# Two output units in turns at each k tile, sigmoids before a convolution tap, and square sums before a row maximum

**Profiler page.** One profiled execution on the slowest core, in us unless ns is written; L12 is line 12 of the kernel. 1 busy time (PEld: TensorE's weight loads), 2 busy tenths in 40 slices (PEclk: granted clock), 3 DMA queues, 4 the chain that ended last, 5 costly groups with the idle time before them and its releaser, 6 DMA issues.

```text
span 2826.9 us, 45588 instructions
## 1 busy us (share of the span) xinstructions
PE 2796.2 (99%) x16386; PEld 2393.3 (85%) x16386; DVE 1661.1 (59%) x2703; ACT 1345.6 (48%) x2076; POOL 1569.7 (56%) x872
## 2 busy tenths in 40 slices
PE   8999999999999999999999999999999999999999
PEld 6998877899889998888999886665688888799987
DVE  6777148677616774135777416579788464467730
ACT  5554256555525554243555334557444444455531
POOL 5775445677546775443777443158633373377743
PEclk9999999999999999999999999999999999999999
DMA  3223322222332223332223332111222342122332
GB/s 136 104 104 114 103 82 82 90 104 104 105 100 94 104 104 104 102 108 79 100 104 119 98 97 77 53 53 61 74 90 69 104 149 75 53 97 109 109 101 76
DMA packets 80683, 267.87 MB, mean 95 GB/s; under 512 B 11168, under 2 KB 13216, under 8 KB 80560
## 3 DMA queue, kind: packets, MB, share of 16 engines
q1 hardware_dynamic: 77904, 262.01, 27.9%
q10 hardware_dynamic: 2656, 4.26, 0.5%
HBM read 263.09 MB, written 2.10 MB: 94 GB/s over the span
## 4 chain that ended last, share of the span: by engine, by line
PE 93%; DVE 4%; issue 1%; ACT 1%; DMA 0%; POOL 0%; ACTq 0%; SPq 0%; DVEq 0%
PE bank L460 17%; PE bank L462 17%; PE bank L461 17%; PE bank L701 10%; PE bank L703 10%; PE bank L702 10%; PE bank L532 1%; PE bank L534 1%; PE bank L533 1%; PE bank L1620 1%; PE bank L2032 1%; PE bank L2899 1%; PE bank L2632 0%; PE bank L2041 0%; PE bank L2612 0%
## 5 line engine op out<-in xcount | busy, mean ns | idle before, releaser
L448 POOL TENSOR_TENSOR w_lo<-w_stage,w_hi 128x1024 fp32r<-128x1024 f32 (+1 forms) x228 | 533.0, 2344 | 725.0 <-ACT w_hi L424 724.4
L424 ACT ACTIVATE w_hi<-w_stage 128x1024 fp32r<-128x1024 f32 (+1 forms) x412 | 421.0, 1027 | 369.8 <-PE bank L462 306.1
L788 POOL TENSOR_TENSOR w_lo<-w_stage,w_hi 128x1024 fp32r<-128x1024 f32 (+1 forms) x176 | 326.5, 1855 | 203.5 <-ACT w_hi L424 203.4
L460 PE MATMUL bank<-xg_hi,w_hi 128*128 128x512 f32 x976 | 396.4, 406 | 5.5 <-DVE h_raw L1048 4.2
L461 PE MATMUL bank<-xg_lo,w_hi 128*128 128x512 f32 x976 | 381.6, 391 | 0.0
L462 PE MATMUL bank<-xg_hi,w_lo 128*128 128x512 f32 x976 | 381.5, 391 | 0.0
L455 POOL TENSOR_TENSOR w_lo<-w_stage,w_hi 128x1024 fp32r<-128x1024 f32 (+1 forms) x96 | 233.2, 2434 | 259.9 <-ACT w_hi L424 215.5
L460 PE MATMUL bank<-h_hi,w_hi 128*128 128x512 f32 x880 | 342.3, 389 | 0.0
L461 PE MATMUL bank<-h_lo,w_hi 128*128 128x512 f32 x880 | 342.3, 389 | 0.0
L462 PE MATMUL bank<-h_hi,w_lo 128*128 128x512 f32 x880 | 342.3, 389 | 0.0
L703 PE MATMUL bank<-xg_hi,w_lo 128*128 128x256 f32 x1056 | 299.2, 283 | 0.0
(11 more groups left out here) (530 smaller groups left out, 6610.3 us busy)
## 6 DMA issues: line engine op xcount, KB each, us to landing
w_stage<-w_up SPq DMA_DIRECT2D x220, 512.0 KB, 4.2
w_stage<-w_down SPq DMA_DIRECT2D x80, 512.0 KB, 3.5
w_stage<-merge SPq DMA_DIRECT2D x36, 512.0 KB, 3.4
w_stage<-w_down SPq DMA_DIRECT2D x40, 384.0 KB, 3.1
w_stage<-hg_qfg SPq DMA_DIRECT2D x12, 512.0 KB, 3.4
w_stage<-rec_r SPq DMA_DIRECT2D x8, 512.0 KB, 3.4
w_stage<-rec_y SPq DMA_DIRECT2D x8, 512.0 KB, 3.5
w_stage<-rec_out SPq DMA_DIRECT2D x8, 512.0 KB, 3.5
```

The costliest lines, as they stand in the source:

```text
L424: act.activation(w_hi[:, r, 0:w], w_stage[:, r, 0:w], ACT.Copy).then_inc(w_hi_ready, 1)
L448: pool.tensor_tensor(w_lo[:, r, 0:w], w_stage[:, r, 0:w], f32(w_hi[:, r, 0:w]), ALU.subtract).then_inc(w_lo_ready, 1)
L460: pe.matmul(out, w_hi[:, r, c], hi, start=start, stop=False)
L788: pool.tensor_tensor(w_lo[:, r, cs], w_stage[:, r, cs], f32(w_hi[:, r, cs]), ALU.subtract).then_inc(w_lo_ready, 1)
```

**Timings so far.**

- median of 3 runs: 2826.0 us
- profiled execution: its time, its span: 2828.72 us, 2826.9 us
- TensorE (PE) busy: 2796.2 us (99%)
- TensorE weight load (PEld): 2393.3 us (85%)
- VectorE (DVE) busy: 1661.1 us (59%)
- ScalarE (ACT) busy: 1345.6 us (48%)
- GpSimd (POOL) busy: 1569.7 us (56%)
- chain that ended last: PE, DVE, issue, ACT: 93%, 4%, 1%, 1%
- mean granted TensorE clock: 0.998 of full speed

**Reference program.**

```python
def recurrent_mixer(x, w_in, conv_w, conv_b, gate_a_w, gate_a_b, gate_x_w, gate_x_b, lam, w_out):
    y, r = jnp.split(x @ w_in, 2, axis=-1)
    y = jax.nn.gelu(y)
    r = causal_depthwise_conv(r, conv_w, conv_b)          # 4 taps
    h = rg_lru(r, gate_a_w, gate_a_b, gate_x_w, gate_x_b, lam)   # 2 block-diagonal gates, sigmoids, scan
    return (y * h) @ w_out

def spatial_gating_mixer(x, w_in, v_norm, w_s, b_s, w_out):
    u, v = jnp.split(jax.nn.gelu(x @ w_in), 2, axis=-1)
    v = rms_norm(v, v_norm)
    ...
    return (u * sg) @ w_out

def cross_attention(h, m, wq, wk, wv, wo, gq, gk):
    q = rmsnorm((h @ wq).reshape(bsz, seq, X_HEADS, X_HD), gq)
    k = rmsnorm((m @ wk).reshape(bsz, n_mem, X_HEADS, X_HD), gk)
    ...
    p = jax.nn.softmax(s, axis=-1).astype(v.dtype)
    ...
```

**Change tried.** A new function runs units 0 and 1 of an output projection in turns: for each k tile it waits for the tile's low part once and issues the three matmuls of unit 0 and then those of unit 1, in two banks; units 2 to 7 follow one by one as before. It replaces the plain projection in the recurrent and the gating stage. In the recurrent stage ScalarE's sigmoids come before the first convolution tap of the same slot. In cross attention VectorE's sum of a head's squares comes before the row maximum of the same slot.

```diff
+    def pe_project_turns(pe, L, hi, lo, ready):
+
+        for k in range(KD):
+            pe.wait_ge(ready, k + 1)
+            for i in range(2):
+                if k == 0:
+                    pe.wait_ge(w_lo_ready, L.base + i + 1)
+                    pe.wait_ge(taken, L.rbase + i + 1 - RING)
+                mm = three_passes(pe, bank[i][:], i, k, hi[:, k, :], lo[:, k, :], k == 0, k == KD - 1)
+                if k == KD - 1:
+                    mm.then_inc(unit_used, 1)
+        for u in range(2, KD):
+            project_unit(pe, L, u // RING, u % RING, hi, lo)
...
     def pe_rec(pe, q):
...
-        pe_project(pe, L, yh_hi, yh_lo, (yh_lo_ready, 0))
+        pe_project_turns(pe, L, yh_hi, yh_lo, yh_lo_ready)
...
     def act_rec(act):
...
         for s in range(2 * KD + 1):
             if s < 2 * KD:
                 split_hi(act, R if s < KD else Y, s % KD // 4, s % 4 + AHEAD)
+            if 0 <= s - SIGMOID_AT < KD:
+                sigmoids(s - SIGMOID_AT)
             if 0 <= s - CONV0_AT < KD:
                 conv0(s - CONV0_AT)
-            if 0 <= s - SIGMOID_AT < KD:
-                sigmoids(s - SIGMOID_AT)
...
     def pe_sgu(pe, q):
...
-        pe_project(pe, L, sgy_hi, sgy_lo, (sgy_lo_ready, 0))
+        pe_project_turns(pe, L, sgy_hi, sgy_lo, sgy_lo_ready)
...
     def dve_cross(dve):
...
+            if n in X_NORM_AT:
+                dve_query_sum(dve, X_NORM_AT[n])
             if n < X_STEPS:
                 row_max(n)
             if n in X_NORM_AT:
-                dve_query_sum(dve, X_NORM_AT[n])
                 dve_query_rms(dve, X_NORM_AT[n])
```

**After the run.** The kernel needs nearly the same time, 0.21% less.

The changed kernel takes 2820.4 us (median of 9 runs, 2818.53 to 2825.32), the kernel before 2827.89 us (9 runs, 2824.01 to 2830.35). The ratio is 0.9979, with a 95% interval of 0.9971 to 0.9987: faster by 3.7 to 8.2 us.

The account below looks back on a forecast made before the run. TensorE was taken to bound the kernel everywhere, so only its waits could be won: 4.2 + 1.5 + 0.2 + 0.3 = 6.2 us less, so 2819.8 us (0.22% less), 8 in 10 between 2817.0 and 2823.5.

Parts of the forecast that it names:

- TensorE bounds everything: Whole kernel: TensorE is busy for 99% of the span, so only its waits, together 6.3 us, can be given back.
- The recurrent output projection loses 4.6 us to the pace of VectorE: Start of that projection: 4.6 us lost in the first unit, 2.7 booked as waits; turns give back 4.2 us.
- 1.36 us of work per tile against about 1.28 us of supply: Recurrent output projection: two units in turns outlast VectorE's supply of a k tile; perhaps 0.4 us of waits stays.
- Both weights are long split: Recurrent output projection: the weights of both units in turns are split long before; no size given.
- The gating projection gives 1.5 us: Gating output projection: one wait of 1.0 us, scaled to a loss of 1.7 us; turns hide it, gain 1.5 us.
- The sigmoids give 0.2 us: Recurrent stage: sigmoids ahead of a 0.77 us tap shorten a 0.9 us wait, but VectorE's taps limit it: 0.2 us.
- The square sum gives 0.3 us: Cross attention: the earlier square sum still needs ScalarE's last square, so it gains 0.3 of the 1.1 us wait.
- The rival that was named: Later taps and row maximum delay VectorE, shifted GpSimd splits stretch its operations: 2828 us; no chance of its own given.

Follow-up runs that it names:

- the kernel with turns at w_out: The kernel before, with turns used only at the w_out projection, whose k tiles are all ready ahead, and neither reorder: 2824.21 us in a single run.

**Why the prediction was right, and where one of its terms missed.**

The main cause of the faster time is that two output units share each k tile while the tiles are still being made. With the turns alone, and both reorders left out, the kernel took 2820.32 us against 2825.72 (ratio 0.9975, 0.9965 to 0.9985), and with the reorders alone 2824.4 us (ratio 0.9995, 0.9986 to 1.0004). The full change took 2820.4 against 2827.89 us (ratio 0.9979); the forecast was 2819.8 against 2826.0, the ratio 0.9978. The two ratios agree better than their parts do: the terms as measured come to 5.4 us where 6.2 were forecast, and the medians lie 7.5 us apart.

- **TensorE bounds everything, so only its waits can be given back.** Held. It was busy for 99% before and after, with the same 16386 matmuls. The 6.3 us that the prediction called the few places where TensorE waits are only those that this change touches: all waits in the list of the kernel before add up to 26.6 us, the longest being 8.2 us at the start of the program.
- **The recurrent output projection loses 4.6 us to the pace of VectorE, of which 2.7 are booked as waits; turns give back 4.2.** It gave 3.98 us: from its first matmul to the first one behind it the projection took 48.02 us before, 44.04 after and 44.03 with the turns alone. The loss had been read from the distance between the first matmul and the take of the first result (10.24 us, of which 5.6 are work), not from the sum of waits, and that was what made the size right. The list of waits alone would have given 2.7 us; against matmuls without any wait (43.5 us for the projection) 4.5 us were lost.
- **1.36 us of work per tile against about 1.28 us of supply, so nearly all waits vanish.** Held, but more narrowly than forecast. The 1.28 us was an eighth of the 10.24 us above, so a pace of TensorE; VectorE ended one low part per 1.33 us (six in 7.96 us, in both profiles). This supply isn't even: where VectorE also takes a result between two tiles, a tile takes 1.80 us, and otherwise about 1.20. So 0.5 us was left over: 192 matmuls 0.227 us apart would take 43.5 us.
- **Both weights are long split.** This was too sure. GpSimd ended the low part of unit 1 at 468.88 us and its first matmul came at 468.97. It cost only 0.07 us (the matmul behind it followed after 0.30 instead of 0.23 us), but the margin was thin. By the same timeline, as an estimate that was not run, three units in turns from the first tile would have waited for the next low part, which GpSimd ended at 474.69 us (it began at 471.72 and took 2.97).
- **The gating projection gives 1.5 us of the 1.7 us that it loses by the same ratio of lost to booked time.** It gave 1.48 us (45.09 to 43.61). Of the 1.7 us the prediction counted 1.5 without saying why, though turns were to hide all of it; what was really lost there was 1.6 us, against the 43.5 us of undelayed matmuls.
- **The sigmoids give 0.2 us.** This step missed, in sign. From the first gate product to the output projection it took 81.68 us, where it had been 81.37. The prediction was right that with the taps as late as before an earlier gate product would wait for them instead: with the sigmoids first in a single slot, the wait for the sigmoids fell from 0.90 to 0.23 us and the next wait, for the taps, grew to 1.25 us, with no gain by the eighth product. What it left out was what the tap had been doing where it stood: it filled the time in which ScalarE would wait for the gate product. Moved in every slot, it leaves 0.60 us idle in the slot before and comes behind the sigmoids, so ScalarE reaches the critical slot 0.67 us later, about as much as the new order saves there. The wait of 0.90 us stayed 0.90. The wait of 0.56 us for the taps at the seventh product went away, and one of 0.91 us for the sigmoids arose at the eighth.
- **The square sum gives 0.3 us, since it also needs the last square of ScalarE.** It gave 0.25 us: from the first scores to the last head's square sums it took 52.50 us in three profiles with the old order and 52.25 in three with the new. VectorE, which had been free of waits there, now waits 0.23 us for that square.

The terms measured are 3.98 + 1.48 - 0.31 + 0.25 = 5.4 us, not 6.2; as a ratio that is 0.9981, inside the measured interval of 0.9971 to 0.9987. The profiled spans lie 9.4 us apart (2826.9 and 2817.5), and the 4.0 us beyond the 5.4 are in three places: 1.0 us before the first product of the first feed-forward layer (66.64 against 65.68 us from the start) and 1.5 us in the attention of the third block, where nothing was changed, and 1.6 us in cross attention behind the last square sums (15.5 against 13.9 us to the last scores). In all three TensorE's granted clock was lower in the profile before; the section on the hardware shows it. The clock also spreads the times of one kernel: of 19 runs of the kernel before, those with a mean granted clock of 0.999 have a median of 2825.5 us (10 runs) and those with 0.997 one of 2828.9 (4 runs). So a term of 0.3 us can be read from stages of a trace but not from the times. At 0.999 the kernel with the turns alone has a median of 2820.1 us (7 runs), 5.5 less than before, which is what its two projections give (3.98 + 1.48).

The rival that was named, later taps and a later row maximum that delay VectorE into new waits for 2828 us, came true only in a small part: in the recurrent stage the waits that came outweighed the one that went by 0.3 us, and the later row maximum cost nothing. The shifted weight splits of GpSimd did not stretch VectorE's work there but spared it: one scan (the recurrence of the gated unit) took 1.22 us after the change and 3.46 before, and with it the wait for the taps went away, as it did in a profile with the old order in which the same scan also took 1.22 us.

**What to carry to other kernels.**

When a consumer waits for each tile of a producer, read the loss from the distance between first and last work, not from the waits that are booked: here about 4.5 against 2.7 us. Let two outputs share each tile while it is scarce, if the weights of both are ready by then; it adds no work and is worth nearly all of that loss (3.98 and 1.48 us here, nothing where the tiles were ready). Before moving an operation ahead of another on an engine off the critical path, look at what the other one fills where it stands, and at what the consumer waits for next.

**What the runs showed of the hardware.**

**The clock of TensorE falls for short stretches in some executions of the same code.** Three stretches of the kernel before (in its first layer, in the attention of the third block and in cross attention), then the same ones of the changed kernel. The columns are: stretch; length; busy time of PE, PEld, DVE, ACT and POOL; granted clock; DMA share and GB/s.

```profile
36.00:46.00 10.00, 6.76 (x18) 5.37 (x19) 8.07 (x13) 3.64 (x5) 5.40 (x3) 0.66 0.29 107
1755.00:1763.00 8.00, 7.39 (x35) 4.49 (x35) 5.70 (x15) 3.98 (x10) 3.75 (x6) 0.79 0.12 50
2418.00:2426.00 8.00, 6.88 (x31) 5.80 (x30) 3.01 (x11) 5.06 (x10) 0.00 (x0) 0.79 0.00 0
```

```profile
36.00:46.00 10.00, 6.67 (x22) 5.41 (x23) 8.19 (x13) 3.64 (x5) 5.31 (x3) 0.83 0.32 107
1748.50:1756.50 8.00, 7.35 (x39) 4.17 (x39) 6.27 (x17) 4.74 (x13) 3.99 (x7) 1.00 0.14 53
2410.00:2418.00 8.00, 7.14 (x43) 6.20 (x42) 3.86 (x13) 5.41 (x11) 0.00 (x0) 1.00 0.00 0
```

In the first stretch, where TensorE waits about 4 us for VectorE, the clock averaged 0.66 before and 0.83 after: part of it was at the lower level (1.2 instead of 2.4 GHz) in both, and less of it after. In the other two it averaged 0.79 before and stayed at 1.00 after. In the third, TensorE had waited 1.12 us for the square sum and then run eight matmuls of one column; the four score matmuls that came next, from 2420.16 us, took 1.67 us, and the same four 1.11 in the changed kernel. From the square sums to the last scores it took 15.5 us before and 13.9 us with the same order in the kernel with turns at w_out, whose clock did not fall there: 1.6 us for one such fall. The Trainium skill, "TensorE: Matmul & The Clock Gate", Part 1, describes these two levels, with activity releasing the slower one; the trace agrees as far as the two levels go. Of three profiles with the old order in cross attention two show a fall there, of three with the new order none. But the same two also show one in the attention of the third block, whose code is the same in all six profiles, and there the other four show none. Whether the shorter wait prevents the fall in cross attention, which would make the reorder worth more than its 0.25 us, stays open with so few profiles.

**VectorE and GpSimd hold each other up, and which one waits depends on which starts first.** In the timeline after, VectorE's subtraction that began at 466.54 us, just behind GpSimd's of 466.33, took 2.88 us and ended 0.5 us after it. The next one with GpSimd at work, at 471.75 us, took 0.68, and GpSimd's, which began at about the same time (471.72), took 2.97 instead of the usual 2.40. The Trainium skill, "SBUF — State Buffer", section "Who interferes with whom", says that a VectorE instruction with two SBUF inputs contends with a GpSimd instruction that reads SBUF; the trace agrees. In the recurrent stage it decides whether the taps come late. The scan behind the fifth gate product in the timeline before, then after:

```profile
421.35 2.40 POOL L455 TENSOR_TENSOR w_lo<-w_stage,w_hi 128x1024 fp32r<-128x1024 f32 x1 [7.11 <-ACT w_hi L424]
421.36 3.46 DVE L1258 TENSOR_TENSOR_SCAN hs<-ga,conv 128x512 f32<-128x512 f32 x1
```

```profile
420.40 1.22 DVE L1273 TENSOR_TENSOR_SCAN hs<-ga,conv 128x512 f32<-128x512 f32 x1
421.06 2.74 POOL L455 TENSOR_TENSOR w_lo<-w_stage,w_hi 128x1024 fp32r<-128x1024 f32 x1 [7.79 <-ACT w_hi L424]
```

With the old order the two start within 0.02 us of each other, and either can come first: in the kernel with turns at w_out both start at 420.09 us, the scan takes 1.22 us and GpSimd's split 3.39. So the first to the eighth gate product took 52.40 and 52.36 us in two kernels with the old order, with a wait of 0.6 us for the taps, and 52.01 us in that third one without it. With the sigmoids first in every slot the split starts 0.7 us behind the scan, and there was no wait for the taps in either profile (52.66 and 52.69 us). The 0.31 us that the sigmoids cost is therefore a difference to profiles in which the taps were late; against the one in which they weren't, the new order costs 0.65 us up to the eighth product.
